# Moving a bias row, the sample values and z_s in a gated-convolution and stick-breaking layer

## The chip, the cores and the metric

The kernel runs on the 8 cores of one Trainium2 chip, each with its own share of the prompt, and no core waits for another. The metric is device time in microseconds (us): the time of the slowest core, as the median of several executions. Engines are named as in the profile: PE is TensorE's matmul and PEld its weight load, DVE is VectorE, ACT is ScalarE, POOL is GpSimd, and SP is SyncE, which here issues nearly all DMAs in program order.

## The reference

One layer takes a prompt of 1024 rows behind 16 learned rows, and 8 running streams of 16 rows. The input x (RMS-normed) goes through one projection whose columns are split:

- B, C, h, z_c: `y_c = silu(z_c) * (B * conv3(C * h))`, a causal convolution of three taps
- q, k, v, z_s: 8 heads of 128; q and k are RMS-normed per head. With `beta = sigmoid(q.k / sqrt(128))`, `A[t,s] = beta[t,s] * prod_{s<j<t} (1 - beta[t,j])` for s < t, and `y_s = silu(z_s) * sum_s A[t,s] v_s`
- g_c, g_s: `m = sigmoid(g_c) * (y_c W_co) + sigmoid(g_s) * (y_s W_so)`, and the output is `x + m W_o`

A running stream also attends to a cache of 512 earlier keys and values, and its new keys and values are returned, as are those of the prompt.

## The kernel before

**Tiling.** Core c owns 128 rows of the prompt and one running stream of 16 rows ("own" rows, 144 columns). Everything is stored turned: features on the 128 partitions, rows along the free axis. Every core computes K and V for all rows that it may attend to, that is 1056 columns ("wide": 16 of the stream, 1040 of the prompt), because the cores do not exchange anything.

**Own blocks.** For each section and each block of 128 output features there is one *own block*, for example `("z_s", 3)`: `own_product` (L449 to L462) multiplies a weight block of 128 x 1024 with the own x in 8 steps (L461) into one of two PSUM banks, `own_bank0` and `own_bank1`, alternately in the order of `plan.own`. Own block n cannot start before the bank of block n-2 was read (`block_out`). g_s and g_c blocks are read by a sigmoid on ScalarE (L910, L904); z_s is read by a sigmoid on ScalarE into one shared tile (L898) and then by VectorE, which multiplies (L1189); co blocks are read by VectorE (L1196).

**K.** For each head `keys(h)` on TensorE makes 72 products of 352 columns in three pieces (L529 to L531), the weights and x each split into a high and a low part. VectorE scales the pieces (L1090), ScalarE squares them (L832) and makes the squares' high part (L835), VectorE the low part (L1117), TensorE takes the mean over the head (`key_mean`, L541 and L542), ScalarE the inverse roots (`key_roots`, L733, function Abs_reciprocal_sqrt, which needs another table than Sigmoid), VectorE refines each root in three steps (L963 to L967) and multiplies it in (L1127), and high and low parts are made again (L842, L1136) for the scores.

**V.** V is made for four heads at once (`values`, L567), in chunks a, b and c of three, three and two tiles. "0a", "0b" belong ahead of the heads, "0c" to head 0, "1a" to head 3, "1b" and "1c" to head 4. V's rows of the stream and of the learned rows come from a separate small product, the *sample values* `("vs", j)` of head j (`values_of_samples`, L580): 16 products of 32 by 128, in an own bank. VectorE evicts each with a copy, three adds and a multiply-add with the bias row (L1166, L1169, L1172); the first of each four heads waits until the bias row's DMA has landed (`bias_in`). The raw weight block `("v", j)` is needed by the sample value and by the two splits (`split_hi` on ScalarE, L791; `split_lo` on VectorE, L1044).

**Order.** Ahead of the heads TensorE does K0, turns the inverse root of x ("R", L550), and then

```
gates(AT_K0); key_mean(0); values("0a"); gates(BESIDE_V0); values("0b")
```

with `AT_K0` = vs0, vs1, vs2, vs3, g_s0 and `BESIDE_V0` = z_s0. In each head h: scores(h) (L594 to L597), in heads 4 and 7 the samples' scores, `gates_first(h)`, keys(h+1), turning A (L550), `gates_between(h)` (the sample values of `V_SPLITS` and z_s), key_mean(h+1), V's chunk if there is one, the blocks of `LAST[h]`, and the weighing of V (L610). `LAST` has four blocks in heads 1, 2, 5 and 6 and one or two in the others. In heads without a V chunk ScalarE reads the first two of `LAST`'s blocks between the three high parts of K(h+1) (L842). Each engine's program is written out in its own order; `gates` on ScalarE and VectorE does that engine's part of the same blocks.

**Loads.** All weight blocks go through a ring of six slots (`w_ring`). SP issues them in the order of `plan.stream`; load n waits until load n-6 was used (`used`, L331): a k or v block when VectorE has split it, a v block also when its sample value was computed, any other block when its product is done. In between SP sends other DMAs, among them the bias row of V for heads 0 to 3, after the load of g_s0 (L386), and, at "stores", it waits for V of heads 0 to 3, stores a part of it and sends the bias row for heads 4 to 7 (L375).

Of the kernel before, what the change touches and what calls it, by code (L numbers as in the profile page):

```python
# [43 lines left out]
GROUP = 4  # L44
# [22 lines left out]
SAMPLE_HEADS = {4: 0, 7: 1}  # L67
# [1 line left out]
Q_PIECES = [(n * BANK, min((n + 1) * BANK, Q_COLS)) for n in range(PIECES)]  # L69


AT_K0, BESIDE_V0 = [("vs", j) for j in range(GROUP)] + [("g_s", 0)], [("z_s", 0)]
LAST = [[("g_s", 1)],
        [("g_s", 2), ("g_c", 0), ("g_s", 3), ("co", 0)],
        [("g_s", 5), ("g_c", 1), ("g_s", 6), ("co", 1)],
# [6 lines left out]

V_TILES = {"a": (1, 2, 3), "b": (4, 5, 6), "c": (7, 8)}
V_IN_HEAD = {0: ["0c"], 3: ["1a"], 4: ["1b", "1c"]}
V_SPLITS = {1: [4], 2: [5, 6], 3: [7]}


def gates_first(h):

    return [("g_s", h)] if h in SAMPLE_HEADS else []  # L90


def gates_between(h):

    return [("vs", j) for j in V_SPLITS.get(h, [])] + ([("z_s", h)] if h else [])


def key_cols(t):
# [9 lines left out]
class Plan:  # L108


    def __init__(self):
        self.own, self.uses, self.stream = [], {}, []
        self.pieces = 0
        for i in range(KC):
            if i == CONV_FIRST:
                self.add_own(*[("q", h) for h in range(HEADS)])
            self.add_own(("C", i), ("h", i), ("B", i), ("z_c", i))
        for key, pieces in [("own_x", 1), ("q", PIECES), ("x", 1), ("K0", PIECES), ("R", 1), ("ss0", 0),
                            ("V0a", PIECES), ("V0b", PIECES)]:
            self.use(key, pieces)  # L120
        first_kv = self.own.index(("B", KC - 1))
        self.stream += self.own[:first_kv] + [("k", 0), ("v", 0)] + self.own[first_kv:] + [("v", j) for j in range(1, GROUP)]
        self.stream += [("g_s", 0), ("k", 1)] + BESIDE_V0
        self.add_own(*AT_K0, *BESIDE_V0)
        for h in range(HEADS):
            items = []
            self.use(f"S{h}", 1)
            if h in SAMPLE_HEADS:
                self.use(f"SS{SAMPLE_HEADS[h]}", 1)
                items += [("ck", 2 * SAMPLE_HEADS[h] + n) for n in range(2)]  # L130
            if h + 1 < HEADS:
                self.use(f"K{h + 1}", PIECES)
            self.use(f"AT{h}", 1)
            if h + 1 < HEADS:
                self.use(f"ss{h + 1}", 0)
            for part in V_IN_HEAD.get(h, []):
                self.use("V" + part, len(V_TILES[part[1]]))
            if h in SAMPLE_HEADS:
                self.use(f"AS{SAMPLE_HEADS[h]}", 1)
            items += gates_first(h) + [("v", j) for j in V_SPLITS.get(h, [])]  # L140
            items += [b for b in gates_between(h) if b[0] != "vs"]
            items += [("k", h + 2)] * (h + 2 < HEADS) + LAST[h]
            if h == GROUP - 1:
                self.add_own(*gates_first(h), *gates_between(h), ("pv", h), *LAST[h])
            else:
                self.add_own(*gates_first(h), *gates_between(h), *LAST[h], ("pv", h))
            if h in SAMPLE_HEADS:
                self.use(f"PS{SAMPLE_HEADS[h]}", 1)
                self.use(f"OS{SAMPLE_HEADS[h]}", 1)
                items += [("cv", 2 * SAMPLE_HEADS[h] + n) for n in range(2)]  # L150
            if h == 1:
                self.stream.append(("stores", 0))
            self.stream += items
        before = len(self.own)
        self.add_own(*[("so", j) for j in range(KC)], *[("o", j) for j in range(KC)])
        self.stream += self.own[before:]
        self.loads = [s for s in self.stream if s[0] != "stores"]
        self.load_of = {s: n for n, s in enumerate(self.loads)}
        self.own_of = {s: n for n, s in enumerate(self.own)}
# [10 lines left out]
def build(nc, d):  # L170
    plan = Plan()
    with ExitStack() as ctx:
# [179 lines left out]
        with nc.Block() as block:  # L352
            @block.sync
            def _(sp):
                def load(n):
                    item = plan.loads[n]
                    if n >= SLOTS:
                        used(sp, plan.loads[n - SLOTS])
                    sp.dma_start(raw(item), d["w_" + item[0]][item[1]]).then_inc(w_in[n % SLOTS], 16)

                def store_values(g):
                    values_ok(sp, g)
                    sp.dma_start(d["v_own"][g], v[:, at_slot(KT - 1), :, :]).then_inc(v_stored, 16)

                for half in range(2):
                    ks = slice(half * KC // 2, (half + 1) * KC // 2)
                    sp.dma_start(xr[:, ks, :], d["x_own"][:, ks, :]).then_inc(own_x_in[half], 16)
                    if half == 0:
                        sp.dma_start(consts[:, :], d["consts"]).then_inc(consts_in, 16)
                n = 0  # L370
                for item in plan.stream:
                    if item[0] == "stores":

                        store_values(0)
                        sp.dma_start(v_bias[:, :], d["b_v"][1]).then_inc(bias_in, 16)  # L375
                        continue
                    load(n)
                    n += 1
                    if n in X_LOAD_AT:
                        k = X_ORDER[X_LOAD_AT[n]]  # L380
                        if k < 2:

                            sp.wait_ge(own_full, 2)
                        sp.dma_start(x[:, k, :], d["x"][k]).then_inc(x_in[X_LOAD_AT[n]], 16)
                    if item == ("g_s", 0):
                        sp.dma_start(v_bias[:, :], d["b_v"][0]).then_inc(bias_in, 16)  # L386
                    if item == ("co", HEADS - 2):

                        group_full(sp, f"K{HEADS - 1}", PIECES)
                        sp.dma_start(xr_late[:, :, :], d["x_own_again"]).then_inc(own_x_again, 16)  # L390
                store_values(1)
                sp.wait_ge(last_u, 2)
                sp.dma_start(d["u_last"], us[:, :, :]).then_inc(stored, 16)
                sp.wait_ge(k_kept, HEADS)
                sp.dma_start(d["k_small"], k_small[:, :, :]).then_inc(stored, 16)
                sp.dma_start(d["v_small"], v_small[0:FIRST, :, :]).then_inc(stored, 16)
                for j in range(KC):
                    block_read(sp, ("o", j))
                    sp.dma_start(d["y"][:, j, :], yc[:, j, :]).then_inc(stored, 16)
                sp.wait_ge(k_stored, 16 * HEADS)  # L400
                sp.wait_ge(v_stored, 16 * 2)
                sp.wait_ge(stored, 16 * (3 + KC))
# [327 lines left out]
            def _(act):  # L730
# [89 lines left out]
                def key_roots(h):  # L820
                    for n in range(PIECES):
                        act.wait_ge(k_mean, PIECES * h + n + 1)
                        root(rk[:, n * PIECE:(n + 1) * PIECE], pieces_of(plan.uses[f"ss{h}"][0] % 2)[:, n, :])
# [90 lines left out]
                    split_hi(("v", j))  # L914
                keys(0)
                key_roots(0)
                gates(AT_K0)
                split_hi(("k", 1))
                query_high(0)
                for n in range(PIECES):  # L920
# [3 lines left out]
                for h in range(HEADS):  # L924
# [7 lines left out]
                        split_hi(("v", j))  # L932
                    if h + 1 < HEADS:
                        keys(h + 1)
                        key_roots(h + 1)
                        gates(gates_between(h))
                        if h + 2 < HEADS:
                            split_hi(("k", h + 2))
                        blocks = LAST[h]
                        for n in range(PIECES):  # L940
                            key_high(h + 1, n)
                            if h not in V_IN_HEAD and n + 1 < PIECES:
                                gates(blocks[:1])
                                blocks = blocks[1:]
                        store_keys(h + 1)
                        gates(blocks)
                    else:
                        gates(gates_between(h) + LAST[h])
# [5 lines left out]
            def _(dve):  # L954
# [286 lines left out]
                for h in range(HEADS):  # L1241
# [3 lines left out]
                    if h in SAMPLE_HEADS:  # L1245
                        g = SAMPLE_HEADS[h]
                        sticks(g, keep_s, beta_s, SKEYS, keeps_ok, scans_ok, f"SS{g}", as_ok)
                    for j in V_SPLITS.get(h, []):
                        split_lo(("v", j))
                    if h + 1 < HEADS:  # L1250
# [1 line left out]
                        square_parts(h + 1)  # L1252
                        copy_a(h)
                        beside = [] if h in V_IN_HEAD else LAST[h][:2]
                        of_samples = [b for b in gates_between(h) if b[0] == "vs"]
                        gates(of_samples)
                        keys(h + 1, (gates_between(h)[len(of_samples):], beside))
                        keys_low(h + 1)
                        if h + 2 < HEADS:
                            split_lo(("k", h + 2))  # L1260
# [100 lines left out]
```

## Time and profile before

| what | us |
|---|---|
| median of 3 runs | 463.79 (463.58 to 464.27) |
| the profiled execution's own time | 464.18 |
| its span on core 4, the slowest | 462.3 |
| spans of the other cores | 458.5 to 461.5 |

The profile is of one execution, on core 4. Times in its rows are microseconds from the first instruction. A row of the timeline merges consecutive instructions of one line; "[7.26 <-DVE v_samples L1169]" is idle time of the engine ahead of the row, and who ended it. The granted clock is the TensorE clock as a share of 2.4 GHz; it has two levels, 1.00 and 0.50, and a stretch that holds both shows a mean. "PE own_bank L580" is the sample values' product, "PE own_bank L461" an own block, "PE group L567" a V chunk.

### The profile page before, as it was taken

The page shows a single profiled execution, that of the slowest core. Times are in us where ns is not written, and L with a number is a line of the kernel's source. Part 1 is how long each engine was busy: PE and PEld are TensorE (multiplying, and loading weights), DVE is VectorE, ACT ScalarE, POOL GpSimd, SP SyncE. Part 2 cuts the span into 40 slices and gives each one's busy share as a digit, 9 for nine tenths or more (in the row PEclk, how much of TensorE's full clock was granted, in tenths as well). Part 3 has the DMA queues.
Part 4 walks back from the last instruction along what each step waited for, and adds up shares of the span by engine and source line. Part 5 has one row for each costly group of instructions (what it writes and reads, how often), then busy time and mean ns, then how long its engine had stood idle before and what let it go on. Part 6 is the DMA issues. An engine that isn't in the chain of part 4 may idle for free.

```text
span 462.3 us, 7325 instructions; the slowest of 8 cores (458.5 to 462.3 us)
## 1 busy us (share of the span) xinstructions
PE 428.1 (93%) x2991; PEld 399.2 (86%) x2991; DVE 244.5 (53%) x481; ACT 162.8 (35%) x268; POOL 8.1 (2%) x31
## 2 busy tenths in 40 slices
PE   1999999998399999999997999999999989899997
PEld 1998989888288897898996998899888989898997
DVE  2555733997562144756667659156612485564321
ACT  2142444544050026247355444047002463731000
POOL 4000000000000000000000000000000000000000
PEclk9999999999589999999998999999999999999999
DMA  7999999950800000084243332151103014556983
GB/s 214 317 296 315 287 323 315 266 150 1 248 9 0 1 0 1 15 268 134 74 162 136 110 130 92 49 180 47 51 1 138 0 52 182 175 161 225 297 258 135
DMA packets 21105, 67.22 MB, mean 145 GB/s; under 512 B 2480, under 2 KB 4784, under 8 KB 21072
## 3 DMA queue, kind: packets, MB, share of 16 engines
q1 hardware_dynamic: 19920, 66.23, 45.4%
q10 hardware_dynamic: 1152, 0.52, 0.4%
q8 instruction: 24, 0.39, 0.3%
q14 instruction: 9, 0.07, 0.1%
HBM read 64.83 MB, written 1.92 MB: 144 GB/s over the span
## 4 chain that ended last, share of the span: by engine, by line
PE 83%; DVE 5%; DMA 5%; ACT 4%; issue 2%; SPq 0%; DVEq 0%; ACTq 0%
PE own_bank L461 32%; PE group L567 19%; PE group L529 7%; PE group L531 7%; PE group L530 7%; PE own_bank L610 4%; DMA w_ring<-in_w_q 2%; DMA own_x<-in_x_own 1%; DMA v_bias<-in_b_v 1%; DVE a_turned L1209 1%; DVE v_samples L1169 1%; PE group L550 1%; PE group L595 1%; PE group L594 1%; PE group L596 1%
## 5 line engine op out<-in xcount | busy, mean ns | idle before, releaser
L461 PE MATMUL own_bank<-own_x_normed,w_ring 128*128 128x144 f32 (+1 forms) x992 | 130.7, 290 | 8.5 <-DVE v_samples L1169 3.8
L461 PEld LDWEIGHTS own_bank<-own_x_normed,w_ring 128*128 128x128 f32 x992 | 126.6, 192 | 11.6 <-issue 9.7
L529 PE MATMUL group<-x_hi,w_k_hi 128*128 128x352 f32 x192 | 62.6, 326 | 0.4 <-issue 0.4
L531 PE MATMUL group<-x_hi,w_k_lo 128*128 128x352 f32 x192 | 62.0, 323 | 0.0
L530 PE MATMUL group<-x_lo,w_k_hi 128*128 128x352 f32 x192 | 61.7, 321 | 0.0
L567 PE MATMUL group<-w_v_hi,x_hi 128*128 128x512 f32 x128 | 50.7, 396 | 0.7 <-DVE a_turned L1209 0.7
L567 PE MATMUL group<-w_v_lo,x_hi 128*128 128x512 f32 x128 | 50.4, 394 | 0.0
L567 PE MATMUL group<-w_v_hi,x_lo 128*128 128x512 f32 x128 | 50.2, 393 | 0.0
L529 PEld LDWEIGHTS group<-x_hi,w_k_hi 128*128 128x128 f32 x192 | 36.1, 188 | 0.9 <-issue 0.9
L530 PEld LDWEIGHTS group<-x_lo,w_k_hi 128*128 128x128 f32 x192 | 36.2, 189 | 0.0
L531 PEld LDWEIGHTS group<-x_hi,w_k_lo 128*128 128x128 f32 x192 | 36.1, 188 | 0.0
L1090 DVE TENSOR_TENSOR k<-group,x_rstd 128x352 f32<-128x352 f32 x24 | 12.5, 522 | 38.0 <-PE group L531 38.0
L832 ACT ACTIVATE k_squared<-k,constants 128x352 f32<-128x352 f32 x24 | 14.1, 587 | 50.3 <-DVE k L1090 50.2
L1153 DVE SCALAR_TENSOR_TENSOR v<-group,x_rstd_by_row,v_bias 128x512 f32<-128x512 f32 x16 | 11.8, 748 | 37.2 <-PE group L567 37.2
L567 PEld LDWEIGHTS group<-w_v_hi,x_hi 128*128 128x128 f32 x128 | 24.1, 189 | 6.3 <-DVE a_turned L1209 1.0
L567 PEld LDWEIGHTS group<-w_v_lo,x_hi 128*128 128x128 f32 x128 | 24.0, 188 | 5.7
L567 PEld LDWEIGHTS group<-w_v_hi,x_lo 128*128 128x128 f32 x128 | 24.1, 188 | 5.4
L1179 DVE TENSOR_TENSOR_SCAN one_minus_beta<-one_minus_beta 128x1056 f32<-128x1056 f32 x8 | 18.9, 2358 | 18.0 <-ACT one_minus_beta L862 18.0
L862 ACT ACTIVATE one_minus_beta<-group 128x1056 f32<-128x1056 f32 x8 | 8.4, 1052 | 43.3 <-PE group L597 43.3
L842 ACT ACTIVATE k_hi<-k 128x352 fp32r<-128x352 f32 x24 | 11.9, 494 | 23.9 <-DVE k L1127 23.9
L461 PE MATMUL own_bank<-y_conv,w_ring 128*128 128x144 f32 x128 | 17.2, 288 | 2.6 <-DVE silu_z_then_y_s L1189 2.6
L733 ACT ACTIVATE k_rstd<-group,eps 128x352 f32<-128x352 f32 x24 | 12.0, 552 | 20.9 <-PE group L542 20.8
(158 smaller groups left out, 593.9 us busy)
## 6 DMA issues: line engine op xcount, KB each, us to landing
x<-in_x SPq DMA_DIRECT2D x8, 528.0 KB, 10.3
w_ring<-in_w_C SPq DMA_DIRECT2D x8, 512.0 KB, 9.2
w_ring<-in_w_h SPq DMA_DIRECT2D x8, 512.0 KB, 8.7
w_ring<-in_w_B SPq DMA_DIRECT2D x8, 512.0 KB, 8.2
w_ring<-in_w_z_c SPq DMA_DIRECT2D x8, 512.0 KB, 8.4
w_ring<-in_w_q SPq DMA_DIRECT2D x8, 512.0 KB, 8.1
w_ring<-in_w_k SPq DMA_DIRECT2D x8, 512.0 KB, 7.1
w_ring<-in_w_v SPq DMA_DIRECT2D x8, 512.0 KB, 4.5
```

What stands on the lines that cost most here:

```text
L461: mm = pe.matmul(o, raw(key)[:, k * P:(k + 1) * P], r, start=k == 0, stop=k == KC - 1)
L529: pe.matmul(o, wkh[:, k, :], xh[:, k, cols], start=k == 0, stop=False)
L530: pe.matmul(o, wkh[:, k, :], xl[:, k, cols], start=False, stop=False)
L531: mm = pe.matmul(o, wkl[:, k, :], xh[:, k, cols], start=False, stop=k == KC - 1)
L567: mm = pe.matmul(o, left[:, k, a:e], right[:, k, :, :], start=k == m == 0, stop=k == KC - 1 and m == 2)
L610: mm = pe.matmul(own_block(("pv", h))[:, 0:OWN], of_tile, at[:, at_slot(t), :], start=t == 1, stop=t == 0)
L733: act.activation(t, bank, ACT.Abs_reciprocal_sqrt, bias=eps[:, 0:1]).then_inc(root_ok, 1)
L832: act.activation(ksq[:, cols], part, ACT.Square, bias=bias_of("k", h)).then_inc(k_sq, 1)
L842: act.activation(k_hi[:, cols], kn[:, cols], ACT.Copy).then_inc(k_high, 1)
L1090: dve.tensor_tensor(out_[:, cols], pieces_of(plan.uses[key][0] % 2)[:, n, :], rx[:, cols], ALU.mult).then_inc(done, 1)
L1153: dve.scalar_tensor_tensor(out=v[:, at_slot(t), :, :].rearrange("p j e -> p (j e)"), in0=group(key)[:, n * BANK:(n + 1) * BANK], scalar=r_ ...
L1179: dve.tensor_tensor_scan(young_first, young_first, young_first, 1.0, ALU.mult, ALU.bypass).then_inc(scanned, 1)
```

## The change

The bias row of V is sent right behind the load of K's first weights, `("k", 0)`. Of the sample values, heads 0 and 1 stay at K0; those of heads 2 and 3 stand behind V's first chunk, in the order vs2, g_s0, vs3, z_s0, so g_s0 goes there too. Sample values 4 and 5 move to head 2 and 6 and 7 to head 3, each ahead of the head's `keys(h+1)` (`gates_first`), with their splits and their place in the stream of loads; head 1 has none now. ScalarE's sigmoid of z_s stands ahead of `key_roots(h+1)`, and VectorE's multiplication of z_s ahead of the whole of `keys(h+1)`, where it stood behind the first piece.

```diff
-AT_K0, BESIDE_V0 = [("vs", j) for j in range(GROUP)] + [("g_s", 0)], [("z_s", 0)]
+AT_K0, BESIDE_V0 = [("vs", 0), ("vs", 1)], [("vs", 2), ("g_s", 0), ("vs", 3), ("z_s", 0)]
-V_SPLITS = {1: [4], 2: [5, 6], 3: [7]}
+V_SPLITS = {2: [4, 5], 3: [6, 7]}
 def gates_first(h):
-    return [("g_s", h)] if h in SAMPLE_HEADS else []
+    return [("g_s", h)] if h in SAMPLE_HEADS else [("vs", j) for j in V_SPLITS.get(h, [])]
 def gates_between(h):
-    return [("vs", j) for j in V_SPLITS.get(h, [])] + ([("z_s", h)] if h else [])
+    return [("z_s", h)] if h else []
# the order of loads (Plan)
-        self.stream += [("g_s", 0), ("k", 1)] + BESIDE_V0
+        self.stream += [("g_s", 0), ("k", 1), ("z_s", 0)]
-            items += gates_first(h) + [("v", j) for j in V_SPLITS.get(h, [])]
-            items += [b for b in gates_between(h) if b[0] != "vs"]
+            items += [b for b in gates_first(h) if b[0] != "vs"] + [("v", j) for j in V_SPLITS.get(h, [])] + gates_between(h)
# SP
-                    if item == ("g_s", 0):
+                    if item == ("k", 0):
                         sp.dma_start(v_bias[:, :], d["b_v"][0]).then_inc(bias_in, 16)
# ScalarE
                 key_roots(0)
-                gates(AT_K0)
                         keys(h + 1)
+                        gates(gates_between(h))
                         key_roots(h + 1)
-                        gates(gates_between(h))
# VectorE
                         sticks(g, keep_s, beta_s, SKEYS, keeps_ok, scans_ok, f"SS{g}", as_ok)
+                    gates(gates_first(h))
                     for j in V_SPLITS.get(h, []):
                         split_lo(("v", j))
                         beside = [] if h in V_IN_HEAD else LAST[h][:2]
-                        of_samples = [b for b in gates_between(h) if b[0] == "vs"]
-                        gates(of_samples)
-                        keys(h + 1, (gates_between(h)[len(of_samples):], beside))
+                        gates(gates_between(h))
+                        keys(h + 1, ([], beside))
```

## Rows read from the trace of the kernel before

**Rows 1.** The page: busy us (share) xinstructions; GB/s in 40 slices.

```profile
PE 428.1 (93%) x2991; PEld 399.2 (86%) x2991; DVE 244.5 (53%) x481; ACT 162.8 (35%) x268; POOL 8.1 (2%) x31
...
GB/s 214 317 296 315 287 323 315 266 150 1 248 9 0 1 0 1 15 268 134 74 162 136 110 130 92 49 180 47 51 1 138 0 52 182 175 161 225 297 258 135
```

**Rows 2.** TensorE's waits: line <- releaser: us in total, times, longest.

```profile
PE own_bank L580 <- DVE v_samples L1169: 7.8, 2, 7.3
...
PE own_bank L461 <- DVE silu_z_then_y_s L1189: 4.1, 4, 1.3
PE own_bank L461 <- DVE v_samples L1169: 3.8, 3, 2.9
```

**Rows 3.** The chain that ended last, 96 to 150 us: start, us, what.

```profile
113.32 0.62 PE own_bank L580 x16
...
114.39 5.79 DMA v_bias<-in_b_v
...
124.98 4.18 PE own_bank L461 x16
...
130.87 16.65 PE group L567 x72
147.52 1.96 PE own_bank L461 x16
```

**Rows 4.** TensorE's timeline, heads 1 to 3 and 5: start, us, instruction, [idle before <-releaser].

```profile
219.28 4.16 PE L461 MATMUL own_bank<-own_x_normed,w_ring 128*128 128x144 f32 x32 [0.75 <-DVE silu_z_then_y_s L1189]
...
227.16 0.41 PE L594 MATMUL group<-k_hi,q_hi 128*128 128x352 f32 x1
...
228.74 0.41 PE L529 MATMUL group<-x_hi,w_k_hi 128*128 128x352 f32 x1
...
245.36 2.88 PE L461 MATMUL own_bank<-own_x_normed,w_ring 128*128 128x144 f32 x16 [2.91 <-DVE v_samples L1169]
...
252.83 4.16 PE L461 MATMUL own_bank<-own_x_normed,w_ring 128*128 128x144 f32 x32 [0.74 <-DVE silu_z_then_y_s L1189]
...
260.71 0.41 PE L594 MATMUL group<-k_hi,q_hi 128*128 128x352 f32 x1
...
368.62 2.12 PE L461 MATMUL own_bank<-own_x_normed,w_ring 128*128 128x144 f32 x16
...
374.99 2.20 PE L461 MATMUL own_bank<-y_conv,w_ring 128*128 128x144 f32 x16 [1.32 <-DVE silu_z_then_y_s L1189]
```

**Rows 5.** Stretches of head 2 and head 5: busy us by engine, granted clock, DMA share, GB/s.

```profile
246.70:250.20 3.50, 3.50 (x16) 3.50 (x15) 1.22 (x4) 1.27 (x3) 0.00 (x0) 0.51 0.24 63
368.60:381.00 12.40, 11.08 (x89) 10.90 (x88) 10.74 (x23) 8.68 (x15) 0.21 (x1) 1.00 0.15 49
```

**Rows 6.** VectorE's timeline at the end of K0.

```profile
114.60 0.52 DVE L1117 TENSOR_TENSOR k_lo<-k_squared,k_hi 128x352 fp32r<-128x352 f32 x1 [0.83 <-ACT k_hi L835]
```

**Rows 7.** SP's timeline, heads 1 and 2: issues of loads.

```profile
215.17 11.09 SPq L359 DMA_DIRECT2D w_ring<-in_w_v  x2
...
259.50 0.33 SPq L359 DMA_DIRECT2D w_ring<-in_w_z_s  x1
```

**Rows 8.** The loads issued at 225.9 and at 259.5, by tile: time to landing.

```profile
DMA to landing us min/median/max: 5.7/5.7/5.7
...
DMA to landing us min/median/max: 5.0/5.0/5.0
```

**Rows 9.** ScalarE's timeline, head 5.

```profile
371.30 1.44 ACT L733 ACTIVATE k_rstd<-group,eps 128x352 f32<-128x352 f32 x3
372.76 1.28 ACT L898 ACT_TABLE_LOAD   x1
374.06 0.38 ACT L898 ACTIVATE sigmoid_z<-own_bank,constants 128x144 f32<-128x144 f32 x1
```

**Rows 10.** VectorE's timeline, head 5.

```profile
371.89 0.52 DVE L963 SCALAR_TENSOR_TENSOR k_squared<-group,k_rstd 128x352 f32<-128x352 f32 x1 [0.50 <-ACT k_rstd L733]
...
373.57 0.58 DVE L1127 SCALAR_TENSOR_TENSOR k<-k,constants,k_rstd 128x352 f32<-128x352 f32 x1
```

## The prediction

> **What bounds the kernel now.** I read the page first: TensorE is busy in 93% of the span, ScalarE and VectorE far less [rows 1]. So time is won where TensorE stands still, or runs at the lower clock, and nowhere else. The waits of TensorE (the second view) name the stalls that this change touches: 7.8 us before the sample values (7.3 of it in one piece), 3.8 us before an own block for a sample value's bank, and 4.1 us in four pieces before an own block for the bank of z_s [rows 2]. The reader should see that each is a wait for VectorE, although VectorE is half idle.
>
> The chain of waits tells why the 7.3 us are there [rows 3]. vs0 is done at 113.32 + 0.62 = 113.94, vs1 some 0.6 later. The bias row of V, issued behind g_s0's weights, is on its way from 114.39 until 120.18. Until then VectorE cannot finish vs0, so its bank stays full and vs2 cannot start. Three evictions lie between 120.18 and g_s0's start at 124.98, 1.6 us each. g_s0 then takes 4.18 us where z_s0 takes 1.96 later: the clock has fallen to its lower level, and it is still there for the mean of K0's squares. V's first chunk starts at 130.87.
>
> The granted clock is the second thing to read. Behind the 2.91 us wait in head 2 [rows 4] it is 0.51 in a stretch of 3.5 us [rows 5], that is the 1.2 GHz level, and TensorE is busy all through it: 3.5 x 0.49 = 1.7 us of work lost. Around a 1.32 us wait in head 5 [rows 4] it stays at 1.00 [rows 5]. So a wait costs its length, and from some length between 1.32 and 2.91 us on it can cost another 1.7.
>
> **The change, part by part.** Durations are of core 4's profiled execution, 464.18 us, of which 462.3 are span and 1.9 lie around it. That is 0.39 above the median of 463.79; I sum against 464.18 and take 0.39 off at the end.
>
> *Ahead of the heads.* The bias row, sent behind K0's weights, lands some 25 us before it is needed. TensorE goes from vs1 straight to the mean of K0's squares. TensorE is there at about 114.5, but the mean's last piece needs VectorE's third low part, done at 114.60 + 0.52 = 115.12 [rows 6]. All six products took 1.7 us at the lower clock (129.16 to 130.87, [rows 3]), so the last two take 0.3 to 0.6 more; V's first chunk starts at about 115.6 instead of 130.87: -15.3. Behind the chunk now stand g_s0 at full clock (1.96, as z_s0's block [rows 3]), and vs2 and vs3 (0.62 each). vs3 needs vs2's bank, evicted in 1.3 us while g_s0 runs, and z_s0 needs g_s0's bank, read by a 0.4 us sigmoid while vs3 runs; I price both at 0, at most 0.5 together. Sum: -15.3 + 1.96 + 1.24 = **-12.1**. VectorE's and ScalarE's work on K0, now beside V's chunk (16.65 us), is some 13 us and is hidden.
>
> The bias row's 256 KB go out while the DMA engines carry 266 GB/s (eighth slice, [rows 1]), so the weights behind it come at most 1.0 us later. The ring paces the loads of this stage and TensorE's waits name none of those weights, so I take 0.
>
> *Sample values of heads 2 and 3's stage (4 to 7).* They stand ahead of K3 and K4, so their bank waits go: in head 2 the 2.91, and the 1.7 of lower clock behind it. But the loads are in a ring of six, and SP issues them in order. Counting through the new order, the slot of ("v", 5) was k3's and the slot of ("v", 7) was k4's; each is free only when VectorE has split that K block, late in the head before. The trace has these two moments: the second V load is issued at 215.17 + 11.09 - 0.33 = 225.93, and the z_s load at 259.50, both in such a slot now [rows 7]. They land 5.7 and 5.0 us later, with other loads behind them as there will be [rows 8]. The heads' scores start at 227.16 and 260.71, and K 1.58 behind them [rows 4]. In the new order vs5 can start at 225.93 + 5.7 + 0.1 = 231.7, while TensorE has done scores and vs4 at 227.16 + 1.58 + 0.6 = 229.3: a **new wait of 2.4 us in head 2**. In head 3 vs7 starts at 259.50 + 5.0 + 0.1 = 264.6 against 260.71 + 1.58 + 0.6 = 262.9: a **new wait of 1.7 us**. Behind the waiting matmul on TensorE's queue stand all of K3 (K4), so everything later moves. Below, these waits cannot be under 0 (loads in time); above, a load that lands 1 us later adds 1 us to each.
>
> Head by head: head 1 loses a sample value (-0.6), head 3 has one more (+0.6). VectorE's evictions (1.6 each) and two splits come ahead of the scaling of K; the first needed piece of K is finished 4 us into K, the last some 11.6, and scores, splits and evictions end before it; 0.
>
> *z_s ahead of the roots.* In heads 1, 2, 5 and 6, whose last part has four blocks, the second block waits for z_s's bank: 0.75, 0.74, 1.32 and 1.32 us [rows 2, 4]. That goes, since z_s's sigmoid needs no table load behind the betas. What is late next is the third block: it needs the bank of the first, read by a gate's sigmoid on ScalarE. In the order before, the table for sigmoids came back right after the roots. Now ScalarE's order is z_s's sigmoid, load for the roots, roots, the split, the first high part of K, load for the sigmoid, gate. In head 5's rows: z_s ends at 368.62 + 2.12 = 370.74 [rows 4]; sigmoid 0.4, load 1.3 [rows 9]; the first refinement starts 0.59 behind the first root (371.30 to 371.89) and its four operations take 2.26 (371.89 to 374.15) [rows 9, 10]; high part 0.5 (as one root, 1.44 / 3), load 1.3, sigmoid 0.4, and 0.2 for the hand-overs. Together 6.9: the third block starts at 377.7. TensorE, not stopped before the second block, would be ready for it at 374.99 - 1.32 + 1.96 = 375.6. So a **new wait of 2.0 us** takes the place of 1.32: +0.7 in each of heads 5 and 6. In head 1: 2.0 - 0.75 - 0.6 = +0.6. In head 2: 2.4 + 2.0 - 2.91 - 0.74 - 1.7 = -0.9. In head 3: 1.7 + 0.6 = +2.3. Heads 3 and 4 have V behind z_s and hide the later roots. Bounds of the third-block wait: 0 if ScalarE loads its table while it waits for the high part, 2.5 if its other work is in the way; the rows of loads run straight behind the activation ahead of them, so I take 2.0.
>
> The row of the load has 1.28 us, and the sigmoid starts 0.02 us behind it [rows 9]. The Trainium skill (ScalarE: Activation LUTs, "What ACT_TABLE_LOAD costs") puts a switch at 2.66 us, a load of 1.28 and a drain of 1.38; by it the two loads on this way would cost 2.8 us more in each of four heads, an estimate of 11 us in all. No drain stands in the row, so the sum keeps the row.
>
> Without any fall of the clock: -12.1 + 0.6 - 0.9 + 2.3 + 1.4 = **-8.7**.
>
> *The clock.* Six new waits (2.4, 1.7, and four of 2.0) lie between 1.32, which cost nothing, and 2.91, which cost 1.7. From 0 to 6 x 1.7 = 10.2. The nearest row for the 2.4 is 2.91; the others are nearer to 1.32. The time is that of the slowest of eight cores, so I take two falls, the 2.4 and one more: +3.4. Forecast **-5.3**: 458.9 for this execution, 458.5 against the median.
>
> **Rivals.**
> 1. *No fall of the clock*: -8.7, 455.1 (against the median, as all below). For it: five of the waits are nearer 1.32. Against: eight cores, and each fall on one of them counts.
> 2. *The loads are in time and vs5 and vs7 don't wait*: -8.7 - 2.4 - 1.7 = -12.8, 451.0. For it: a load alone could land sooner than these two, which have others behind them. Against: four others follow at once in the new order too.
> 3. *The clock falls behind every new wait*, the slower side: -8.7 + 10.2 = +1.5, 465.3. Its place is heads 1, 2, 3, 5 and 6, its price 1.7 each; it is slower than before from six falls on the slowest core (five leave -0.2). Against: waits of 1.7 and 2.0 would all have to act like 2.91.
> 4. *A switch of table holds ScalarE twice as long as its load.* Two loads on the way to the third block, 1.28 more each, in four heads: 10.2; -5.3 + 10.2 = +4.9, 468.7. For it speaks the rule above. Against: [rows 9] show the next activation right behind a load.
> 5. *The bias isn't what holds vs2*: then the first part gives nothing. The chain goes through that transfer [rows 3] and the mean is moved ahead of vs2 anyway; I give it 1 in 100, near no change.
>
> **How the numbers follow.** Forecast (one to four falls, 456.8 to 461.9) 0.64; rival 1 0.15; rival 2 0.08; five falls, about no change, 0.05; rival 3 0.04; rival 4 0.03; rival 5 0.01. The range 452.8 to 462.0 leaves out most of rival 2, and rivals 3 to 5 with the five falls: some 0.2. A measurement here tells 0.2% (0.9 us) from no change. Faster 0.87, same 0.06, slower 0.07.
>
> **What would show it.** In the changed kernel's waits, the 7.3 us are gone and V's first chunk starts near 115.6 with the clock at 1.00; TensorE waits for a V weight load ahead of K3 and of K4, by 2.4 and 1.7; the third block of the last part in heads 1, 2, 5, 6 waits for a gate's sigmoid, about 2.0, behind a table load; z_s's bank holds no one. The prediction is wrong if these waits are missing (faster), if the clock falls more than four times (slower), or if V's first chunk does not start before 118.

## The result and the profile after

The changed kernel takes 458.53 us, the median of 4 runs (457.85 to 458.82). The kernel before took 464.03 beside it (463.58 to 464.49). The ratio is 0.9879, with an interval of 0.9862 to 0.9896: 5.5 us faster, against 5.3 forecast. On the chips of most experiments some cores ran for long stretches at a granted clock of 0.81, under the kernel before too; there, the lengths of single heads are compared, on cores whose clock shows no such stretch (called undisturbed).

The page of the profiled execution, which took 458.82 us, has a span of 456.9 us on core 6, the slowest, and the same work in it as [rows 1]:

```profile
PE 427.9 (94%) x2991; PEld 399.2 (87%) x2991; DVE 244.3 (53%) x481; ACT 163.2 (36%) x268; POOL 8.0 (2%) x31
```

The cores' spans, 449.6 to 456.9, lie 7.3 us apart; before they lay 3.8 apart. In TensorE's waits on core 6 (line, releaser: total, times, longest) all three groups of [rows 2] are gone and others stand there:

```profile
PE own_bank L460 <- ACT gate_s L909: 4.1, 2, 2.1
PE own_bank L460 <- ACT gate_c L903: 4.1, 2, 2.1
...
PE own_bank L579 <- issue: 1.6, 1, 1.6
```

The first two are the third blocks of `LAST` in heads 1, 2, 5 and 6. The third is vs5 in head 2, which waits for its weights.

Ahead of the heads, the chain of waits (start, us, what) answers [rows 3]:

```profile
114.20 0.54 DVE k_lo L1115
...
114.78 0.43 PE group L540
...
115.38 16.70 PE group L566 x72
132.07 0.57 PE own_bank L579 x16
132.65 2.16 PE own_bank L460 x16
134.80 0.57 PE own_bank L579 x16
135.38 2.19 PE own_bank L460 x16
137.56 16.69 PE group L566 x72
```

V's first chunk starts at 115.2 in the timeline (115.38 here, where the step before it is counted out). There is no pause from there to the second chunk.

ScalarE's timeline in head 1 shows the way to the gate, and then TensorE's shows who waits:

```profile
202.62 0.38 ACT L897 ACTIVATE sigmoid_z<-own_bank,constants 128x144 f32<-128x144 f32 x1 [0.79 <-PE own_bank L460]
203.02 1.28 ACT L732 ACT_TABLE_LOAD   x1
204.31 1.44 ACT L732 ACTIVATE k_rstd<-group,eps 128x352 f32<-128x352 f32 x3
205.63 1.06 ACT L790 ACTIVATE w_k_hi<-w_ring 128x1024 fp32r<-128x1024 f32 x1
207.19 0.50 ACT L841 ACTIVATE k_hi<-k 128x352 fp32r<-128x352 f32 x1 [0.50 <-DVE k L1125]
207.71 1.28 ACT L909 ACT_TABLE_LOAD   x1
209.00 0.38 ACT L909 ACTIVATE gate_s<-own_bank,constants 128x144 f32<-128x144 f32 x1
```

```profile
209.53 2.20 PE L460 MATMUL own_bank<-own_x_normed,w_ring 128*128 128x144 f32 x16 [2.06 <-ACT gate_s L909]
...
215.45 0.41 PE L593 MATMUL group<-k_hi,q_hi 128*128 128x352 f32 x1
...
217.14 0.64 PE L579 MATMUL own_bank<-w_ring,x_of_samples 128*32 128x128 f32 x16
219.44 0.64 PE L579 MATMUL own_bank<-w_ring,x_of_samples 128*32 128x128 f32 x16 [1.65 <-issue]
...
241.76 3.84 PE L460 MATMUL own_bank<-own_x_normed,w_ring 128*128 128x144 f32 x16 [2.07 <-ACT gate_s L909]
```

The last block takes 3.84 where the first takes 2.20. The stretches (the column before DMA's share is the granted clock) say why: behind one gate wait the clock stays, behind the other it falls to the 1.2 GHz level.

```profile
209.50:213.00 3.50, 3.47 (x28) 3.50 (x29) 3.40 (x8) 1.41 (x4) 0.00 (x0) 1.00 0.08 22
...
241.70:245.20 3.50, 3.44 (x15) 3.47 (x15) 3.40 (x8) 1.17 (x3) 0.00 (x0) 0.51 0.06 19
368.00:371.50 3.50, 3.50 (x18) 3.50 (x17) 3.40 (x8) 0.88 (x2) 0.00 (x0) 0.51 0.08 23
398.70:402.20 3.50, 3.50 (x17) 3.50 (x17) 3.26 (x7) 0.55 (x2) 0.00 (x0) 0.51 0.21 71
```

Core 6 has three such falls, in heads 2, 5 and 6, all behind a gate wait. All eight cores wait 2.06 to 2.07 us at these four places, and behind 20 of the 32 waits the clock falls: 2, 3, 1, 4, 1, 4, 3 and 2 times on cores 0 to 7. Core 4, with one fall, is the fastest.

Below, a head's length is the time from its first scores product to that of the next head:

| | ahead | 0 | 1 | 2 | 3 | 4 | 5 | 6 | 7 to the end |
|---|---|---|---|---|---|---|---|---|---|
| before, core 4 | 166.01 | 32.11 | 29.03 | 33.56 | 38.48 | 55.21 | 28.47 | 28.50 | 50.93 |
| after, core 6 | 154.09 | 32.11 | 29.25 | 33.88 | 39.47 | 55.30 | 30.91 | 30.91 | 51.02 |
| after, core 4 | 152.29 | 32.08 | 30.91 | 30.38 | 39.47 | 55.20 | 29.08 | 29.24 | 50.94 |

From the first line to the second, the slowest core of each profile: -11.9 ahead of the heads, and +6.6 in them.

### The profile page after: what moved, and what is told of

Read it like the earlier page. It is cut to its first block, busy times and chain, and to the rows that moved or that the text cites. A ratio compares the mean times of both kernels' runs of the same rounds, so it can differ in the third digit from the quotient of the medians.

```text
span 456.9 us, 7325 instructions; the slowest of 8 cores (449.6 to 456.9 us)
## 1 busy us (share of the span) xinstructions
PE 427.9 (94%) x2991; PEld 399.2 (87%) x2991; DVE 244.3 (53%) x481; ACT 163.2 (36%) x268; POOL 8.0 (2%) x31
## 4 chain that ended last, share of the span: by engine, by line
PE 74%; DVE 10%; ACT 6%; DMA 5%; issue 3%; SPq 1%; DVEq 0%; ACTq 0%
PE own_bank L460 29%; PE group L566 20%; DMA w_ring<-in_w_z_c 5%; PE group L528 5%; PE group L530 5%; PE group L529 5%; PE own_bank L609 4%; DVE w_v_lo L1042 2%; PE group L549 1%; PE group L594 1%; PE group L595 1%; PE group L593 1%; ACT k_squared L831 1%; ACT k_hi L834 1%; DVE a_turned L1207 1%
## 5 line engine op out<-in xcount | busy, mean ns | idle before, releaser
L460 PE MATMUL own_bank<-own_x_normed,w_ring 128*128 128x144 f32 (+1 forms) x992 | 132.4, 293 | 12.2 <-ACT gate_s L909 4.1
L460 PEld LDWEIGHTS own_bank<-own_x_normed,w_ring 128*128 128x128 f32 x992 | 128.2, 194 | 14.8 <-issue 12.2
L841 ACT ACTIVATE k_hi<-k 128x352 fp32r<-128x352 f32 x24 | 11.9, 497 | 23.8 <-DVE k L1125 23.8
L460 PEld LDWEIGHTS own_bank<-y_conv,w_ring 128*128 128x128 f32 x128 | 16.9, 196 | 0.3 <-issue 0.2
```

The source lines that it names most:

```text
L460: mm = pe.matmul(o, raw(key)[:, k * P:(k + 1) * P], r, start=k == 0, stop=k == KC - 1)
L841: act.activation(k_hi[:, cols], kn[:, cols], ACT.Copy).then_inc(k_high, 1)
```

## The experiments

The theory after this reading: (A) the order of V's first chunk gives the 11.9, the move of z_s takes some of it back through the gate waits and the falls behind them, and the loads of vs5 and vs7 wait for ring slots. The rivals were that the bias row's early issue is what counts, that z_s behind the roots would wait as long, and that the load waits come from elsewhere.

### The bias row

The early bias alone, in the kernel before:

```
-                    if item == ("g_s", 0):
+                    if item == ("k", 0):
                         sp.dma_start(v_bias[:, :], d["b_v"][0]).then_inc(bias_in, 16)
```

> The kernel before with the bias row alone sent behind K0's weights. Theory A (the bias is half of the 12 us, the other half is that vs2, vs3 and g_s0 stood ahead of the mean): VectorE can finish vs0 at about 116.6, so vs2, vs3 and g_s0 wait 2.2, 1.1 and 1.1 us for their banks, V's first chunk starts at 123 to 125 instead of 130.9, and the rest is as before: 456 to 458, some 0.985 of before. Rival B (the late bias is all of it): V's chunk at about 119, 452. Rival C (the bias is hidden anyway, VectorE's evictions hold the bank): 463 to 464.

Core 4, undisturbed, has a span of 454.3, and its timeline answers the 7.3 of [rows 2]:

```profile
114.61 0.65 PE L580 MATMUL own_bank<-w_ring,x_of_samples 128*32 128x128 f32 x16 [2.32 <-DVE v_samples L1169]
116.26 0.64 PE L580 MATMUL own_bank<-w_ring,x_of_samples 128*32 128x128 f32 x16 [1.00 <-DVE v_samples L1169]
118.00 4.18 PE L461 MATMUL own_bank<-own_x_normed,w_ring 128*128 128x144 f32 x16 [1.10 <-DVE v_samples L1169]
```

The waits are those of theory A (2.2, 1.1, 1.1). With the bias there, the three evictions still hold TensorE 4.4 us, and g_s0 still runs at the lower clock (4.18). From K0's start to V's first chunk it is 25.3 us, where before it is 27.6 to 30.2 by core, and after 15.1. So the early bias is the smaller part, by itself, and less than the half that theory A gave it.

The reverse, the new order with the bias behind g_s0's load again, was run twice; in the first run no core was undisturbed in the stretch in question, so it tells nothing of it.

```
-                    if item == ("k", 0):
+                    if item == ("g_s", 0):
```

> The changed kernel with the bias row sent behind g_s0's weights again, where it lands near 120. Theory A: V's first chunk still starts at about 115, since the mean of K0 stands ahead of vs2; VectorE stands still until 120 and comes to vs2 some 2 us late behind the chunk, so 2 us, or 4 with a fall of the clock: 460.5 to 462.5. Rival B (the early bias is what brings the gain): 469 or more. Rival C: no difference, 458.5, then VectorE has room enough beside the chunk.

> The changed kernel with the bias row behind g_s0's weights, as once before, since there the clock in V's first chunks was 0.81 and the chunk long. Theory A: at clock 1.00 V's chunk takes 16.65 us, VectorE comes to vs2 1 to 2 us late, so the start of the first scores is 1 to 2 us, or with a fall of the clock 3, later behind V's first chunk than the 38.8 of the changed kernel. Rival C: 38.8 as well, VectorE has room enough and the bias row's early sending is worth nothing by itself here.

In the second run, cores 6 and 7 were undisturbed there. From V's first chunk to the first scores, core 6 takes 39.30 us and core 7 38.82; in the changed kernel core 6 takes 38.87. The one new wait, on core 6:

```profile
PE own_bank L579 <- DVE v_samples L1167: 0.4, 1, 0.4
```

That is at vs3. The 1 to 3 us that theory A expected are not there. With the new order the early issue is worth 0 to 0.45 us: V's first chunk covers the transfer anyway.

The four kernels together separate the order from the bias. The time from K0's first product to the first scores, in us, on undisturbed cores:

| | bias row late | bias row early |
|---|---|---|
| old order | 62.89 to 65.51 (before, all cores) | 60.55 and 60.80 (cores 5 and 4) |
| new order | 54.40 and 53.92 (cores 6 and 7) | 53.92 to 53.99 (after, all cores) |

So the new order gives 6.6 to 6.9 us with the bias row early and 8.5 to 11.6 with it late; the early bias gives 2 to 5 in the old order and next to nothing in the new one.

### The sample values and their loads

Sample values 4 to 7 put back behind the turning of A:

```
-V_SPLITS = {2: [4, 5], 3: [6, 7]}
+V_SPLITS = {1: [4], 2: [5, 6], 3: [7]}
...
-    return [("g_s", h)] if h in SAMPLE_HEADS else [("vs", j) for j in V_SPLITS.get(h, [])]
+    return [("g_s", h)] if h in SAMPLE_HEADS else []
...
-    return [("z_s", h)] if h else []
+    return [("vs", j) for j in V_SPLITS.get(h, [])] + ([("z_s", h)] if h else [])
...
-            items += [b for b in gates_first(h) if b[0] != "vs"] + [("v", j) for j in V_SPLITS.get(h, [])] + gates_between(h)
+            items += gates_first(h) + [("v", j) for j in V_SPLITS.get(h, [])] + [b for b in gates_between(h) if b[0] != "vs"]
```

> The changed kernel with sample values 4 to 7 where they were: one in head 1, two in head 2, one in head 3, each behind the turning of A, their splits and loads too. Theory A (moving them ahead of K takes head 2's 2.91 us bank wait and its fall of the clock away, for waits on loads that are shorter): head 2 is longer again, 33.5 us or more between the starts of its scores and the next, against 30.3 to 31.9; head 1 some 0.6 longer, head 3 back from 39.5 to 38.5. In all about 2 slower than the changed kernel: 460.5. Rival B (the move costs more in load waits than it saves): 456 or less.

Core 4, at a mean clock of 0.992, in head 2:

```profile
232.43 3.63 PE L460 MATMUL own_bank<-own_x_normed,w_ring 128*128 128x144 f32 x16 [2.91 <-DVE v_samples L1167]
```

The 2.91 us wait of [rows 4] is back, with a fall behind it. Head 2 takes 34.6 to 35.1 us on cores 4 to 7, against 30.2 to 33.9 in the changed kernel. Heads 1 to 3 together take 103.0 to 103.6 on these four cores, against 100.5 to 102.6 on the eight of the changed kernel. The means lie 1.9 us apart: this part of the change gives about the 2 us of theory A.

Why does the changed kernel's core 6 wait 1.65 for vs5's weights, and core 4 not at all in head 2? SP's issues (the second load of each row starts 0.33 before the row's end) and the first product of the scores, on core 6:

```profile
202.61 11.69 SPq L358 DMA_DIRECT2D w_ring<-in_w_v  x2
```

and on core 4:

```profile
200.77 11.69 SPq L358 DMA_DIRECT2D w_ring<-in_w_v  x2
```

```profile
215.28 0.41 PE L593 MATMUL group<-k_hi,q_hi 128*128 128x352 f32 x1
```

The load goes out at 213.97 and at 212.13, which is 59.88 and 59.84 us behind the first scores of the same core: the same. Two other things differ. On core 4 the clock fell in head 1, and its scores of head 2 start 3.15 us behind the issue, on core 6 only 1.48 (215.45): the fall ahead of the scores delays TensorE, and not the VectorE split that frees the slot. And the same load took longer on core 6. Its time from issue to landing, on core 6 and on core 4:

```profile
DMA to landing us min/median/max: 5.4/5.4/5.4
```

```profile
DMA to landing us min/median/max: 3.8/3.8/3.8
```

vs4 is done 2.3 behind the scores. So without a fall a load that lands within 1.48 + 2.3 = 3.8 us holds no one, and with one 3.15 + 2.3 = 5.5 will do. By this estimate core 4 would not have waited without its fall either, and core 6 would not have waited with one: either difference is enough. Over the eight cores this load took 3.2 to 5.4 us. In head 3 both are seen. Cores 0, 1, 2, 4 and 7, which have no fall in head 2, wait 0.21, 1.43, 0.60, 0.35 and 0.03 for v7, which took 3.9, 5.1, 4.3, 4.1 and 3.7; cores 3, 5 and 6, which have one, don't wait (core 6: issued at 246.21, scores at 249.33, landing 4.2).

That the ring causes the wait was tried by sending `("k", h + 2)` behind the first block of `LAST` in heads 1 and 2, so that vs5 and vs7 get an earlier slot:

```
-            items += [("k", h + 2)] * (h + 2 < HEADS) + LAST[h]
+            ahead = 1 if h in (1, 2) else 0
+            items += LAST[h][:ahead] + [("k", h + 2)] * (h + 2 < HEADS) + LAST[h][ahead:]
```

> The changed kernel with the order of loads changed in heads 1 and 2: the load of the next K weights goes behind that of the head's first gate, so that v5 and v7 get the slots of gates, which are free some 8 us sooner. Theory A (vs5 and vs7 wait because their slot is that of a K block): no wait of TensorE ahead of K3 or K4. Where the clock does not fall in the heads ahead of them that saves 1.65 and 0.4 to 0.6; where it falls, the wait was hidden already. Together 0.5 to 2 less: 457 to 458. Rival B (the wait is the speed of the transfers): the waits stay, 458.5.

On core 6 (span 449.0, one fall in the heads):

```profile
PE own_bank L461 <- ACT gate_c L904: 4.1, 2, 2.1
PE own_bank L461 <- ACT gate_s L910: 4.1, 2, 2.1
```

No sample value waits on any core for its weights, since the two loads now go out some 10 us ahead of the scores; they took 3.2 to 4.3 us, and even 5.4 would be in time. So it is the late slot that lets a load be waited for, against rival B, and the landing sets how long. Where no fall comes, head 2 takes 30.24 to 30.26. Cores 4 to 7, undisturbed, still span 449.0 to 454.9, with one to four falls.

### z_s and the gates

z_s alone, in the kernel before:

```
-                        key_roots(h + 1)
                         gates(gates_between(h))
+                        key_roots(h + 1)
...
-                        of_samples = [b for b in gates_between(h) if b[0] == "vs"]
-                        gates(of_samples)
-                        keys(h + 1, (gates_between(h)[len(of_samples):], beside))
+                        gates(gates_between(h))
+                        keys(h + 1, ([], beside))
```

> The kernel before with z_s alone put ahead of the roots on ScalarE and ahead of K's pieces on VectorE. Theory A (that part of the change costs time by itself): heads 5 and 6 take 29.1 us, or 30.8 with a fall of the clock, against 28.4 before; heads 1 and 2 lose some 1.3 each; in all 3 to 8 slower, 467 to 471. Rival B (it removes 4.1 us of waits and is a gain): 460. Rival C (it only shows a cost together with the sample values' new places): heads 5 and 6 stay at 28.4, 464.

The ratio is 1.0127 (1.0099 to 1.0155): slower, 468.66 and 469.11 against a median of 462.87 for the kernel before on that chip. The waits of the slowest core, 0, have no z_s in them, and the gates in its place:

```profile
PE own_bank L461 <- ACT gate_c L904: 4.1, 2, 2.1
PE own_bank L461 <- DVE v_samples L1169: 3.8, 3, 2.9
PE own_bank L461 <- ACT gate_s L910: 3.7, 2, 2.1
```

Heads 5 and 6 take 29.1 to 29.2 without a fall and 30.8 to 30.9 with one; before, 28.3 to 28.5. This part of the change, alone, costs some 6 us.

The same read from the other side, the changed kernel with z_s behind the roots again (the reverse edit):

> The changed kernel with z_s put back: its sigmoid behind the roots, its multiplication behind the first piece. Theory A (putting z_s ahead costs time, since the table for sigmoids now comes back between the first high part and the first gate): in heads 1, 2, 5 and 6 the 2.06 us waits of the third block go and about 1.3 us waits of the second block for z_s's bank come back, with no fall of the clock behind them. 4 x 0.7 less, and three falls of 1.7 less on the slowest core: 458.5 - 7.9 = about 450.6, 0.97 of the kernel before. Rival B (z_s ahead saves the 4.1 us of waits that the kernel before had for its bank): 462.6. Rival C (nothing either way, since the clock falls behind waits of 1.3 us as well): 456 to 458.

Two cores were undisturbed, with spans of 444.4 and 447.6. Core 1:

```profile
PE own_bank L460 <- DVE silu_z_then_y_s L1187: 5.3, 4, 1.3
PE own_bank L579 <- issue: 3.1, 2, 1.6
```

The z_s waits are back (1.32 each), no fall follows any of them, and heads 5 and 6 are back at 28.3 to 28.5 on all cores. So rivals B and C fell. With the 1.9 us that lie around a span, the two cores are at 446.3 and 449.5, a little under theory A's 450.6.

The load waits are now in both heads, 1.50 and 1.64. No fall stands ahead of head 2's scores on any core of this run; still, four cores wait 1.24 to 1.86 for vs5's weights, which took 4.7 to 5.3 us to land there, and four at most 0.10, where they took 3.3 to 3.6. Core 4 waits 1.79 and 2.31 for its two loads, and a fall follows both.

z_s left early, and the first gate's sigmoid put right behind the roots on ScalarE, so that only one table load lies on its way behind them and no high part of K:

```
                         key_roots(h + 1)
+                        blocks = LAST[h]
+                        if h not in V_IN_HEAD:
+                            gates(blocks[:1])
+                            blocks = blocks[1:]
                         if h + 2 < HEADS:
                             split_hi(("k", h + 2))
-                        blocks = LAST[h]
                         for n in range(PIECES):
                             key_high(h + 1, n)
-                            if h not in V_IN_HEAD and n + 1 < PIECES:
+                            if h not in V_IN_HEAD and n == 0:
```

> The changed kernel with one move on ScalarE: in heads 1, 2, 5 and 6 the sigmoid of the first gate stands right behind the roots, ahead of the split of the next K weights and of the high parts. Theory A (the third block waits for the table load behind the first high part): that sigmoid ends some 1.9 us sooner, the 2.06 us waits shrink to 0.1 to 0.4, the clock doesn't fall any more in these heads: 4 x 1.8 and three falls of 1.7 less, 446 to 448. Rival B (the third block waits for something else, or the high parts, now later by some 0.8 us, hold the next head's scores): 456 to 460.

On core 6 (span 445.8):

```profile
PE own_bank L579 <- issue: 2.3, 2, 1.6
PE own_bank L609 <- ACT gate_c L903: 1.5, 2, 0.7
PE own_bank L609 <- ACT gate_s L909: 1.2, 2, 0.6
```

The four waits of 2.06 are down to 0.12 and 0.13, and with them every fall in heads 5 and 6 is gone. A smaller one comes up at the weighing of V, whose bank waits for the third gate, read behind the last high part. Cores 4 to 7 span 445.8 to 450.8; the two higher ones have one fall each, behind a load wait.

Those two cores show that the length of a wait alone doesn't tell whether a fall follows. On core 5 the clock stays behind a wait of 2.01 us and falls behind one of 3.10:

```profile
217.50:220.90 3.40, 3.40 (x25) 3.37 (x22) 3.20 (x8) 0.99 (x2) 0.00 (x0) 1.00 0.88 212
250.80:254.10 3.30, 3.30 (x13) 3.30 (x13) 2.99 (x11) 0.00 (x0) 0.00 (x0) 0.50 0.74 237
```

On core 7 it falls behind 1.87 and stays behind 2.83:

```profile
217.70:221.00 3.30, 3.30 (x13) 3.30 (x12) 3.06 (x10) 0.24 (x1) 0.00 (x0) 0.50 0.98 314
250.70:254.00 3.30, 3.30 (x22) 3.30 (x22) 3.06 (x10) 0.35 (x1) 0.00 (x0) 1.00 0.96 350
```

### Both remedies

The three gates each one place earlier on ScalarE (the first behind the roots, the second and third behind the first and second high parts), and the loads in the order above:

```
-            items += [("k", h + 2)] * (h + 2 < HEADS) + LAST[h]
+            ahead = 1 if h in (1, 2) else 0
+            items += LAST[h][:ahead] + [("k", h + 2)] * (h + 2 < HEADS) + LAST[h][ahead:]
...
                         key_roots(h + 1)
+                        blocks = LAST[h]
+                        if h not in V_IN_HEAD:
+                            gates(blocks[:1])
+                            blocks = blocks[1:]
                         if h + 2 < HEADS:
                             split_hi(("k", h + 2))
-                        blocks = LAST[h]
```

> The changed kernel with that order of loads and with ScalarE's gates moved up in heads 1, 2, 5 and 6: the first ahead of the next split, the second behind the first high part, the third behind the second, ahead of the third high part. Theory A (what is left in these heads is the wait of the weighing of V, 0.62 to 0.74 us, for the third gate's sigmoid, which stood behind the third high part; and the loads): heads 5 and 6 take 27.7 us, head 1 27.6, head 2 about 28.9, head 3 about 39. The best core of the run with the first gate moved alone took 445.8; less 4 x 0.7, 1.6 and 0.6: about 441. Rival B (the third gate ahead of the third high part holds the next scores): heads 5 and 6 stay at 28.4 or more, and only the loads' 2 us are won: 444.

Two of its four runs, those with all cores undisturbed, were at 442.17 and 442.97. It was run again on another chip, beside the changed kernel:

> The kernel with the gates moved up and the loads reordered, a second time, for its time beside the others: spans of 439 to 441 on all cores with no fall of the clock, 442 to 443 in device time, against 458.5 for the changed kernel and 464 for the kernel before. If its waits had only been luck of the core (rival), spans would spread by several us as the changed kernel's do.

> The changed kernel itself, for comparison on the same chip: spans of 449 to 457, with one to four falls of the clock on a core behind the 2.06 us waits for a gate's sigmoid; device time 458 to 459.

It takes 443.04 (442.86 to 443.35), a ratio of 0.9569 (0.9552 to 0.9586) to the kernel before, 462.87 on that chip. The changed kernel's one undisturbed run there was 455.9, under the 458 to 459 expected. In the kernel with both remedies, the longest waits of the heads on the slowest core, 6, are these:

```profile
PE group L567 <- DVE a_turned L1211: 1.2, 2, 0.7
PE group L656 <- DVE a_turned L1211: 1.1, 1, 1.1
...
PE group L656 <- ACT a_samples_turned L880: 1.0, 1, 1.0
```

and its fastest and slowest core:

```profile
core 2: 439.5 us, clock 1.000
...
core 6: 441.1 us, clock 1.000
```

No own block and no sample value waits in the heads, no clock falls, and the cores lie 1.6 us apart. Heads 1, 2, 5 and 6 take 27.2, 28.3, 27.5 and 27.5.

## Why the prediction was right, and where it was not

**The time** came out as forecast: 458.53 against 458.5, and -5.4 between the two spans against -5.3. Two of its terms were wrong, the load waits and the number of falls, and that they cancelled was luck.

**Ahead of the heads** (-12.1): -11.9 measured. V's first chunk starts at 115.22 where 115.6 was forecast, the clock is at 1.00, and the stalls between vs2 and z_s0, bounded at 0.5, are not there. Counted from K0's start, on core 4 before and core 6 after, the chunk comes 15.1 us sooner, and the way from it to the first scores is 3.6 longer; 0.4 of the 11.9 is only that K0 starts later on the one core than on the other (100.50 and 100.10). The reading of the chain in [rows 3] was right in that the bias row held vs2 (7.3 became 2.3 when it alone was early). But what gives the 12 us is the order, with which the early bias hardly matters (0 to 0.45).

**The load waits** were mis-sized: 2.4 in head 2 and 1.7 in head 3 were forecast, 1.65 and 0 measured on core 6, 0 and 0.35 on core 4. Their mechanism is right, since another order of loads takes them away. The larger error is in the landings. The 5.7 and 5.0 of [rows 8] are those of core 4; in the same profile the other cores show 3.3 to 6.4 and 3.4 to 5.2 for these two loads, and in the changed kernel vs5's and vs7's weights took 3.2 to 5.4 and 3.7 to 5.1. The smaller error is that falls and load waits were added, where a fall in the head before gives the load 1.7 us more. For head 3 on core 6 that hides some 0.5, an estimate: its load took 4.2 from issue to landing, where 3.8 would have been in time without the fall. For core 6's head 2 the forecast summed 5.8 from issue to start; core 6 shows 219.44 - 213.97 = 5.5, an issue 1.48 ahead of the scores where 1.23 was taken, and vs4 done 0.15 later than taken.

**The gate waits**: 2.0 forecast, 2.06 measured, at the four places. In heads 5 and 6 +0.7 was forecast without a fall and +0.6 and +0.7 measured (29.08 and 29.24 on core 4). Head 1 gave +0.2, not +0.6; no run shows why.

**The table switch.** Both loads on this way take 1.28, and the activation behind each starts 0.01 later (203.02 + 1.28, then 204.31; 207.71 + 1.28, then 209.00). The Trainium skill (ScalarE: Activation LUTs, "What ACT_TABLE_LOAD costs") adds a drain of 1.38 to each; the trace of after does not agree either, and rival 4 fell.

**The clock.** Two falls were taken for the slowest core, one of them behind the load wait of head 2. The slowest core has three, and all are behind gate waits. The step that failed is the ranking of waits by their nearness to 2.91: the 2.06 waits, called nearer to 1.32, were followed by a fall 20 times of 32, and in the early-bias kernel four cores of eight waited 2.91 in head 2 without one.

**The sum.** Without its falls, core 6 would stand at -5.4 - 3 x 1.7 = -10.5, where -8.7 was forecast: the load waits were 0.75 and 1.7 shorter, partly made up by a 0.47 wait of V's chunk in head 3. The third fall, 1.7, gave this back. Rival 1 (no fall, 455.1, which is a span of 453.2) did not come on the slowest core, which has three. Cores 4 and 2, with one fall each and load waits of 0.35 and 0.60, are even lower, at 449.6 and 450.6, but the time is the slowest core's. Rival 2 (no load waits) was half true. In head 2 seven of eight cores don't wait, on four of them (0, 3, 4 and 7) because the load landed within 3.8 us, on the other three, by the same estimate, because a fall in head 1 hid the wait; but the time doesn't come down, since the falls are left. Rival 3 (six falls) did not come: no core of the profiled execution had more than four. Rival 5 fell with the early bias alone.

**What stays open** is what decides whether a wait of some 2 us is followed by a fall. The same wait, at the same place, was on one core and not on the next; a wait of up to 1.76 never was, in the undisturbed stretches of the heads, between 1.79 and 2.91 both happened, and the two longest, 3.10 and 3.13, were followed by one.

## What to carry to other kernels

When an engine's step is moved earlier, count through that engine's order for the next thing that TensorE will wait for: z_s came early, and the gate, which then stood behind two table loads, the roots and a high part of K, became the late one, at a cost of some 6 us by itself, hidden in a gain of 12. Do not add a delay of TensorE to waits for engines that the delay doesn't touch, since each gives the other time. Read a transfer's landing on all cores before it goes into a sum: for one load it was 3.2 us on one core and 5.4 on another. Where cores differ, compare the lengths of single stretches by core: the falls of the clock stand apart there, and the kernel here that has no waits of 2 us in its heads has neither the falls nor the spread.

## What the hardware showed that was not expected

A wait of 2.06 us of TensorE was followed by a stretch of 3.4 us at the 1.2 GHz level in 20 of 32 cases, so each of these waits cost 2.06 or 3.8 us, by core and head. A wait of 2.91, which was followed by a fall on all cores of the profiled execution of before, wasn't on cores 1 to 4 of the early-bias kernel, and was on its other four. And a wait of 1.79 (core 4, with z_s undone) was.
